# Down products by channel halves, and a final norm that goes by halves over three engines

## The edit

In `down` the half of 512 output channels becomes the outer loop and the chunk of hidden channels the inner one, in both k steps. Once the last matmul of the lower half in k = 1 is done, a new semaphore `half_down` is raised, and ScalarE rounds the lower half of y upon it, not upon the end of all down products. In the final norm the squares are taken by halves of the channels: ScalarE takes the lower halves of both token tiles and the upper half of tile 0, VectorE the upper half of tile 1, and the sums are joined in one operation. GpSimd multiplies token tile 1 by the norm weights into `xg`. VectorE scales tile 0 and ScalarE tile 1, each in two halves, into `final_out`, and four stores of 256 KB replace two of 512 KB.

```diff
--- before.py
+++ after.py
@@ -265,6 +265,8 @@
         sel = sel_mem[:, :].rearrange("p (t j n) -> p t j n", t=NT, j=QB)
         sel_plain = sel_mem[:, :].bitcast(F32).rearrange("p (t n) -> p t n", t=NT)
         gfin = in_ring("gfin", FINAL_AT, 0, [P, D])[:, :]
+        xg = in_ring("xg", FINAL_AT, D, [P, D])[:, :]
+        final_out = in_ring("final_out", FINAL_AT + 1, 0, [P, NT, D])[:, :, :]
 
         ident = sb("ident", [P, P])
         before = sb("before", [P, P])
@@ -295,6 +297,7 @@
         sin = sb("sin", [P, NT, ROT])
 
         ss = sb("ss", [P, NT])
+        ss_upper = sb("ss_upper", [P, NT])
         var = sb("var", [P, NT])
         inv = sb("inv", [P, NT])
         rstd = sb("rstd", [P, NT])
@@ -392,6 +395,7 @@
         gather_ps = sem("gather_ps")
         selT_ps = sem("selT_ps")
         hidT_ps = sem("hidT_ps")
+        half_down = sem("half_down")
         scatter_ps = [sem(f"scatter_ps{n}") for n in range(2)]
 
 
@@ -455,6 +459,9 @@
         y_dve = sem("y_dve")
         x_added = sem("x_added")
         final_done = sem("final_done")
+        final_act = sem("final_act")
+        final_rstd = sem("final_rstd")
+        gained = sem("gained")
 
 
         on_act = [n for n, step in enumerate(STEPS) if n <= G_U or is_gate(step)]
@@ -622,10 +629,13 @@
 
             sp.wait_ge(pair_freed, (end - 1) * STAGES + 1)
             sp.dma_start(gfin, norm_final_g.rearrange("(a d) -> a d", a=1).to_broadcast([P, D])).then_inc(gfin_landed, 16)
-            for t in range(NT):
-                sp.wait_ge(final_done, t + 1)
-                sp.dma_start(out[0, t * P:(t + 1) * P, :], xn[:, t * D:(t + 1) * D]).then_inc(out_stored, 16)
-            sp.wait_ge(out_stored, 16 * NT)
+            for n in range(2):
+                cols_n = slice(n * 512, (n + 1) * 512)
+                sp.wait_ge(final_done, n + 1)
+                sp.dma_start(out[0, 0:P, cols_n], final_out[:, 0, cols_n]).then_inc(out_stored, 16)
+                sp.wait_ge(final_act, n + 1)
+                sp.dma_start(out[0, P:S, cols_n], final_out[:, 1, cols_n]).then_inc(out_stored, 16)
+            sp.wait_ge(out_stored, 16 * 2 * NT)
 
         def router_loads(act):
 
@@ -672,6 +682,11 @@
                 alone(pool)
                 gp.affine_select(out=wsT[:, :, :], in_=wsT[:, :, :], compare_op=ALU.is_ge, fill=0.0, base=0,
                                  pattern=[[0, HEADS], [1, P]], channel_multiplier=-1).then_inc(tri_done, 1)
+            pool.wait_ge(gfin_landed, 16)
+            for n in range(2):
+                pool.wait_ge(ss_act, 2 * DEPTH + 1 + n)
+                cols_n = slice(n * 512, (n + 1) * 512)
+                gp.tensor_tensor(xg[:, cols_n], x[:, 1, cols_n], gfin[:, cols_n], ALU.mult).then_inc(gained, 1)
 
 
         def scalar_program(act):
@@ -853,7 +868,7 @@
                     sc.activation(silu, psB[:, 0, :], ACT.Silu).then_inc(silu_act, 1)
                     act.wait_ge(hidT_ps, g + 1)
                     sc.activation(hidT.rearrange("p c n -> p (c n)"), psD[:, 0, :], ACT.Copy).then_inc(hidT_act, 1)
-                    act.wait_ge(pair_freed, g * STAGES + STAGES)
+                    act.wait_ge(half_down, g + 1)
                     if not first:
                         act.wait_ge(scatter_ps[1], g)
                     y_rounded(g, 0, y_main)
@@ -866,13 +881,23 @@
                 end = over_next + (l + 1) * MAIN_PAIRS
                 with act.Fori(0, nc.s_assert_within(over_next - over + 1, 1, MAX_PAIRS - LAST)) as i:
                     pair(start + LAST + i)
+                act.wait_ge(pair_freed, end * STAGES)
                 y_rounded(end - 1, 1, y_final)
 
             sqrt_table()
+            act.wait_ge(x_added, end * 2)
+            for t in range(NT):
+                ins = sc.activation(xn[:, t * D:t * D + 512], x[:, t, 0:512], ACT.Square, accum_out=ss[:, t:t + 1])
+            ins.then_inc(ss_act, 1)
             act.wait_ge(x_added, end * 2 + 1)
-            sc.activation(xn[:, 0:D], x[:, 0, :], ACT.Square, accum_out=ss[:, 0:1]).then_inc(ss_act, 1)
+            sc.activation(xn[:, 512:D], x[:, 0, 512:D], ACT.Square, accum_out=ss_upper[:, 0:1]).then_inc(ss_act, 1)
             act.wait_ge(inv_dve, 3 * DEPTH + 1)
             sc.activation(rstd[:, :], inv[:, :], ACT.Sqrt).then_inc(root, 1)
+            act.wait_ge(gained, 2)
+            act.wait_ge(final_rstd, 1)
+            for n in range(2):
+                cols_n = slice(n * 512, (n + 1) * 512)
+                sc.activation(final_out[:, 1, cols_n], xg[:, cols_n], ACT.Copy, scale=rstd[:, 1:2]).then_inc(final_act, 1)
 
 
         def vector_program(dve):
@@ -1356,13 +1381,18 @@
                 ins.then_inc(final_link, 1)
                 dve.wait_ge(final_link, link_n[0])
 
-            last(v.tensor_tensor_reduce(xn[:, D:2 * D], x[:, 1, :], x[:, 1, :], 1.0, 0.0, ALU.mult, ALU.add, ss[:, 1:2]))
             dve.wait_ge(ss_act, 2 * DEPTH + 1)
-            variance(ss[:, :], 1.0 / D, last)
-            last(newton_step(3 * DEPTH + 1, last))
+            v.tensor_scalar(ss[:, :], ss[:, :], 1.0 / D, EPS, ALU.mult, ALU.add)
+            last(v.tensor_tensor_reduce(xn[:, D + 512:2 * D], x[:, 1, 512:D], x[:, 1, 512:D], 1.0, 0.0, ALU.mult, ALU.add, ss_upper[:, 1:2]))
+            dve.wait_ge(ss_act, 2 * DEPTH + 2)
+            last(v.scalar_tensor_tensor(var[:, :], ss_upper[:, :], 1.0 / D, ss[:, :], ALU.mult, ALU.add))
+            v.reciprocal(inv[:, :], var[:, :]).then_inc(inv_dve, 1)
+            newton_step(3 * DEPTH + 1, last).then_inc(final_rstd, 1)
             dve.wait_ge(gfin_landed, 16)
-            for t in range(NT):
-                v.scalar_tensor_tensor(xn[:, t * D:(t + 1) * D], x[:, t, :], rstd[:, t:t + 1], gfin[:, :],
+            dve.wait_ge(final_rstd, 1)
+            for n in range(2):
+                cols_n = slice(n * 512, (n + 1) * 512)
+                v.scalar_tensor_tensor(final_out[:, 0, cols_n], x[:, 0, cols_n], rstd[:, 0:1], gfin[:, cols_n],
                                        ALU.mult, ALU.mult).then_inc(final_done, 1)
 
 
@@ -1648,12 +1678,14 @@
                 def down(i, k, tail):
 
                     at = [expert_arrived(i, (4 + k) * QB + j, tail) for j in range(QB)]
-                    for c in range(2):
-                        for n in range(2):
+                    for n in range(2):
+                        for c in range(2):
                             for j in range(QB):
                                 w = slot(at[j], SLOT).rearrange("p (c n) -> p c n", c=2)
                                 ins = te.matmul(psC[j * BLK:(j + 1) * BLK, n, :], hidT[:, 2 * k + c, j * BLK:(j + 1) * BLK],
                                                 w[:, c, n * 512:(n + 1) * 512], start=k == 0 and c == 0, stop=k == 1 and c == 1)
+                        if k == 1 and n == 0:
+                            ins.then_inc(half_down, 1)
                     ins.then_inc(pair_freed, 1)
 
                 def scatter(g, n, last=False):
```

## The program it belongs to

```python
def rms_norm(x, g):
    xf = x.astype(jnp.float32)
    y = xf * lax.rsqrt(jnp.mean(xf * xf, axis=-1, keepdims=True) + EPS)
    return (y * g.astype(jnp.float32)).astype(x.dtype)

def hier_moe(h, ...):                  # top-1 group of 4, then top-2 of its 8 experts
    ...
    def expert_block(args):
        tok_b, e = args
        xb = xt[tok_b]
        hid = jax.nn.silu(xb @ w_gate[e]) * (xb @ w_up[e])
        return hid @ w_down[e]         # 512 -> 1024 channels
    ...
    out = jnp.zeros((t_tok, d), xt.dtype).at[buf_tok].add(yb)

def reference(x, ...):                 # x (1, 256, 1024) f32, 2 layers
    for l in range(DEPTH):
        x = x + token_mixers(rms_norm(x, norm_mix_g[l]), ...)
        x = x + hier_moe(rms_norm(x, norm_ffn_g[l]), ...)
    return rms_norm(x, norm_final_g)
```

## Where the time went without the edit

| what | value |
|---|---|
| time, median of 3 runs | 1439.09 us (1438.97 to 1439.96) |
| the profiled execution's own time | 1437.3 us |
| its span | 1435.6 us |
| mean granted TensorE clock | 0.992 |
| TensorE busy | 1385.5 us, 97% of the span |
| VectorE busy | 559.2 us, 39% |
| ScalarE busy | 361.2 us, 25% |
| GpSimd busy | 6.3 us, 0% |
| down products (L1655, 128x512 f32, x1024) | 227.2 us, 595 ns each |
| gate and up products (L1644, 128x512 f32, x2048) | 458.8 us, 595 ns each |
| HBM traffic in most slices of the expert pairs | 420 to 422 GB/s |

### Profiler output for the unedited kernel

One profiled execution on the slowest core, in us unless ns is written; L12 is line 12 of the kernel. 1 busy time (PEld: TensorE's weight loads), 2 busy tenths in 40 slices (PEclk: granted clock), 3 DMA queues, 4 the chain that ended last, 5 costly groups with the idle time before them and its releaser, 6 DMA issues.

```text
span 1435.6 us, 17698 instructions
## 1 busy us (share of the span) xinstructions
PE 1385.5 (97%) x7295; PEld 833.4 (58%) x7295; DVE 559.2 (39%) x882; ACT 361.2 (25%) x532; POOL 6.3 (0%) x36
## 2 busy tenths in 40 slices
PE   5999999999999999999889999999999999999996
PEld 5899888644444444444378988885444444444442
DVE  6686655432221221221267757355222122122213
ACT  5554442311111111111155444422111111111111
POOL 0000000000000000000000000000000000000000
PEclk9999999999999999999989999999999999999999
DMA  8655767899999999999946457578999999999995
GB/s 282 195 189 177 252 203 278 347 422 421 421 421 421 421 420 421 421 422 421 405 138 220 153 200 265 204 317 346 422 421 420 420 421 422 421 421 421 420 421 226
DMA packets 101125, 490.19 MB, mean 341 GB/s; under 512 B 8717, under 2 KB 12085, under 8 KB 51893
## 3 DMA queue, kind: packets, MB, share of 16 engines
q1 hardware_dynamic: 99940, 488.72, 85.4%
q10 hardware_dynamic: 1104, 0.34, 0.1%
HBM read 487.98 MB, written 1.05 MB: 341 GB/s over the span
## 4 chain that ended last, share of the span: by engine, by line
PE 89%; DVE 7%; issue 2%; ACT 1%; DMA 0%; DVEq 0%; SPq 0%; ACTq 0%
PE psB L1644 31%; PE psC L1655 16%; PE psA L1392 13%; PE psB L1392 12%; PE psA L1633 8%; PE psA L1670 3%; PE psA L1671 2%; DVE parts L944 2%; PE psD L1697 1%; DVE score_work L1039 1%; DVE top L1038 1%; ACT parts L740 1%; PE psC L1608 1%; DVE score_work L1034 0%; DMA rows<-in_conv_w_dram 0%
## 5 line engine op out<-in xcount | busy, mean ns | idle before, releaser
L1644 PE MATMUL psB<-slot,uT 128*64 128x512 f32 x2048 | 458.8, 595 | 0.0
L1644 PEld LDWEIGHTS psB<-slot,uT 128*64 128x64 f32 x2048 | 141.2, 137 | 268.4 <-issue 265.6
L1655 PE MATMUL psC<-slot,ybT_plain 128*64 128x512 f32 x1024 | 227.2, 595 | 2.8 <-ACT ybT_plain L855 2.7
L944 DVE TENSOR_TENSOR parts<-slot,parts 128x2048 fp32r<-128x2048 f32 (+1 forms) x80 | 177.4, 2248 | 70.3 <-ACT parts L740 70.0
L740 ACT ACTIVATE parts<-slot 128x2048 fp32r<-128x2048 f32 (+1 forms) x80 | 147.9, 1879 | 92.8 <-PE psA L1392 50.1
L1655 PEld LDWEIGHTS psC<-slot,ybT_plain 128*64 128x64 f32 x1024 | 70.9, 137 | 135.1 <-issue 128.2
L1268 DVE TENSOR_TENSOR x<-x,psA 128x1024 f32<-128x1024 f32 x62 | 75.7, 1221 | 186.3 <-PE psA L1671 186.3
L1392 PE MATMUL psB<-parts,hT_parts 128*128 128x512 f32 x448 | 138.9, 391 | 0.2
L1633 PEld LDWEIGHTS psA<-sel_mem,xn 128*128 128x128 f32 x1024 | 119.2, 192 | 27.0 <-issue 25.7
L839 ACT ACTIVATE rel_parts<-psC 128x512 fp32r<-128x512 f32 x62 | 37.1, 598 | 385.5 <-PE psC L1655 259.3
L1633 PE MATMUL psA<-sel_mem,xn 128*128 128x128 f32 x1024 | 127.4, 278 | 2.5 <-DVE sel_mem L1227 2.5
(11 more groups left out here) (302 smaller groups left out, 1179.2 us busy)
## 6 DMA issues: line engine op xcount, KB each, us to landing
slot<-in_expert_w_gate_dram SPq DMA_DIRECT2D x128, 1024.0 KB, 21.7
slot<-in_expert_w_up_dram SPq DMA_DIRECT2D x128, 1024.0 KB, 23.2
slot<-in_expert_w_down_dram SPq DMA_DIRECT2D x128, 1024.0 KB, 24.3
slot<-in_w_in_dram SPq DMA_DIRECT2D x56, 1024.0 KB, 5.1
slot<-in_w_out_dram SPq DMA_DIRECT2D x8, 1024.0 KB, 5.1
slot<-in_w_proj_b_dram SPq DMA_DIRECT2D x4, 1024.0 KB, 5.0
slot<-in_w_proj_c_dram SPq DMA_DIRECT2D x4, 1024.0 KB, 4.9
slot<-in_w_proj_a_dram SPq DMA_DIRECT2D x4, 1024.0 KB, 5.0
```

The source lines that it names most:

```text
L944: v.tensor_tensor(low_part, mix_slot(i), high_part, ALU.subtract).then_inc(low_dve, 1)
L1644: ins = te.matmul(psB[j * BLK:(j + 1) * BLK, o, :], xT[:, 4 * half + c, j * BLK:(j + 1) * BLK], w[:, c, :], start=half == 0 and c == 0, st ...
L1655: ins = te.matmul(psC[j * BLK:(j + 1) * BLK, n, :], hidT[:, 2 * k + c, j * BLK:(j + 1) * BLK], w[:, c, n * 512:(n + 1) * 512], start=k == ...
```

## On the chip

Change in run time: -0.32%.

| | kernel before | changed kernel |
|---|---|---|
| first set, median | 1439.18 us (6 runs, 1438.97 to 1441.25) | 1434.27 us (6 runs, 1433.88 to 1438.46) |
| ratio, 95% interval | | 0.9968 [0.9955, 0.9981] |
| second set, median (below) | 1438.99 us (31 runs, 1436.36 to 1441.74) | 1437.03 us (12 runs, 1433.56 to 1438.97) |
| ratio, 95% interval | | 0.9988 [0.9979, 0.9997] |
| profiled execution, time and span | 1437.3 and 1435.6 us | 1438.46 and 1436.7 us |

The changed kernel was faster, by 4.9 us in the first set and by 2.0 us in the second; the prediction was 1.9 us. One thing has to be known to read the traces: the profiled execution of the changed kernel is the slowest of its six, 1.2 us slower than the profiled one of the kernel before. The other five had spans of 1432.1 to 1433.6 us at a mean granted clock of 0.992, this one 1436.7 us at 0.990.

A forecast was written before the change was run, and what follows sets the result against it. The prediction took TensorE, busy 97% of the span, as the limit in the pairs, with gains only behind the last down products: 1.0 + 1.0 - 0.1, about 1.9 us, giving 1437.2 us, within 1435.8 to 1438.7.

The forecast's parts named there:

- I expect nothing from the 31 pairs before the last: In all pairs but the last, the new order keeps the same matmuls and weight loads, so no gain there.
- a hitch of 0.22 us in the down products of every pair: TensorE loses 0.22 us in all 32 pairs: 7.0 less 1.9 gives 1444.2 us; slower by over 0.2% had chance 0.06.
- The additions end 1.2 us earlier at the very end: After the last down products, early rounding lets the two adds end at about 1426.0, not 1427.2: 1.2 us won.
- The squares give back only 0.2 us: In the final norm, squares by halves end at about 1427.5, losing 0.2 of the 1.2 us; 1.0 stays.
- GpSimd's products matter to ScalarE alone: Final norm, open term: two products of 1652 ns end at 1429.8, making ScalarE's half late by 0.9: 1438.1 us.
- The scaling on two engines gives 1.0 us: Final scaling, 2.48 us on VectorE, becomes two halves of 0.7 on each of two engines: 1.0 to 1.1 won.
- Four stores cost 0.1 us net: At the end, four 256 KB stores end sooner behind the last result but start in one heap: -0.1 in the sum.

## Looking back

### Why the prediction missed: the time came from the layer boundary, not from the final norm

**The result in one line.** The kernel became 4.9 us faster in six runs (ratio 0.9968 [0.9955, 0.9981]) and 2.0 us in twelve others (0.9988 [0.9979, 0.9997]), and all of it that is shown comes from the order of the down products with ScalarE's early rounding. It shortens the uncovered chain behind the down products by 1.1 us at the end of each layer. At the end of layer 1 this is won; at the very end GpSimd's products and the four stores take it back. With the order alone the kernel took 1437.2 us beside 1439.0 (0.9983 [0.9974, 0.9992]); with the new final norm, the scalings and the stores alone it took 1439.3 us (1.0004 [0.9995, 1.0012]). The forecast was 1437.2 us, within 1435.8 to 1438.7; the 1434.27 us of the six runs lie below that range, and a gain over 0.2% had been given a chance of 0.12.

**"I expect nothing from the 31 pairs before the last": this step failed.** The pairs that follow one another were judged rightly, 27.72 us each in both kernels, and the rival, a hitch of 0.22 us in the down products of every pair, did not come: they take 7.09 us in both. But pair 16 is the last of its layer. Its scatter has no following pair to hide behind either, and the norm of layer 2 waits for it. From the end of the down products there to the normed rows it took 7.95 us before and 6.82 us after, 1.13 us that were left out of the sum. The timeline of the kernel before shows it plainly: from 712 to 720 us stands the same chain of rounding, scatter, additions, squares and root as from 1422 to 1430 us.

**The additions end 1.2 us earlier at the very end: right.** 4.96 us behind the down products before, 3.82 after, and 3.83 with the order alone.

**The squares give back only 0.2 us, and GpSimd's products matter to ScalarE alone: failed.** The prediction left open whether GpSimd's result comes too late for ScalarE, and did not see it as a load on VectorE. Its two products took 2.94 us together and ended at 1430.1, ahead of rstd at 1431.3. ScalarE never waited for them; VectorE did. Its half square took 1.78 us and its sum of two columns 1.09. In a kernel without the product, which leaves the norm weights out of token tile 1, they took 0.69 and 0.16 and the tail was 2.02 us shorter; there the way from the additions to the root was 0.4 us shorter than before and gave nothing back. The small sum, begun at 1429.02, ended when GpSimd's second product did, at 1430.1. The Trainium skill, "SBUF — State Buffer", section "SBUF: two separate sides", says that VectorE and GpSimd share a port pair that is given to one of them for a whole instruction, and that a VectorE instruction with two inputs in SBUF contends with a GpSimd instruction that reads there. By that rule the trace agrees: the two VectorE instructions that grew read two operands in SBUF (the square reads x twice), and both are short once GpSimd does nothing.

**The scaling on two engines gives 1.0 us: right.** 2.48 us became 1.41 on VectorE and 1.33 on ScalarE beside it; from rstd to the last scaled half it is 0.99 us less.

**Four stores cost 0.1 us net: too little.** From the last scaled half to the end of the span it took 3.2 us before and 3.8 us after. The four are issued one behind the other, at 1432.23, 1432.62, 1433.10 and 1433.59, so the last, ScalarE's second half, leaves 0.8 us after its data is ready at 1432.76.

**The sum.** At the end: -1.1 for the additions, +1.6 for the norm, -1.0 for the scaling, +0.7 for the stores, +0.2 together where 1.9 us had been forecast. At the layer boundary: -1.1 us. That the 2.0 us of the twelve runs are near the forecast is a coincidence: the gain is in another place.

**What these rows leave.** They explain 0.9 us, -1.1 and +0.2. The rest is a matter of TensorE's granted clock, and it is not settled. In both traces without spare matmuls and with the old order, the first products of layer 2 ran partly at 1.2 GHz, and the way from the normed rows to the first result took 15.32 and 15.02 us; with the new order it took 13.21, 13.22 and 13.22 us in three traces and 14.99 in a fourth. In all of them the first of these products starts 5.84 or 5.85 us behind the normed rows, whatever the clock. So up to 2.1 us more are won there when the slow stretch ends before the products begin, and it may be that the shorter chain makes that more frequent. But the next place can take it back: over the whole way from pair 16 to pair 17 the four traces with the new order are 2.1, 0.9, 1.9 and 3.2 us shorter than the 291.97 us before. Twenty spare matmuls in TensorE's wait, which is 5.6 us, took the slow stretch away where it was, and with the old order another came in its place; the time did not change (1439.1 us beside 1438.9).

The Trainium skill, "TensorE: Matmul & The Clock Gate", section "What's actually happening", says that the clock is low by default and is released by activity, judged in windows that do not start with the kernel. By that rule slow stretches fall differently from execution to execution, and the traces agree: one and the same kernel had full speed near 92 us in one trace and a granted clock of 0.89 from 85 to 100 us in another.

With the 2.1 us the account comes to 3.0 us or 1436.2 us, which is inside the forecast range. That the six runs lie below it is not explained: five of them took 1433.9 to 1435.4 us, and the only one with a trace is the slow one, 1438.46. Sixty runs of the kernel before went from 1434.9 to 1441.9 us with a median of 1439.0, eighteen of the changed kernel from 1433.6 to 1439.0 with a median of 1435.9. Six runs are a small draw from such a spread, but four of the six lie below 1434.5 us and only one of the other twelve, so something that differed between the two occasions is not excluded either. Neither was tested.

### What to carry to other kernels

Look for every place where a chain stands uncovered, not only for the last: a loop's exit occurs once in each layer, and a change to what stands behind it is worth its time as often. An engine that is idle is not free for work beside another one: before a product goes to GpSimd, look at which VectorE instructions run at that moment, read two operands from SBUF and lie on the chain; here two of them grew by 1.09 and 0.93 us. A slow stretch of TensorE's clock costs only what it lays on work that the chain waits for, so compare where it falls and not how long it is. Where a kernel's own runs are spread by 7 us, a gain of 2 us has to be read from stretches of the trace that start and end at the same instructions, and confirmed with a dozen runs.

### What the hardware showed that was not expected

A VectorE sum over 128x2 elements, 0.16 us alone, took 1.09 us while GpSimd worked on a 128x512 product; the two ended together, at 1430.11 and 1430.10 us, so here the length of the wait followed from GpSimd's instruction and not from VectorE's. GpSimd's 128x512 product of two f32 tiles took 1.27 and 1.71 us. TensorE, given unused matmuls for 4.6 us of its wait, still fell to 1.2 GHz a few us later in one kernel, 1.4 us after a wait of 2.7 us for VectorE had ended; in another kernel it kept full clock after the same wait. The first products of layer 2 started 5.84 or 5.85 us behind the normed rows in all eight traces, at half clock and at full clock.
